# Order of the first loads, of the row scales and of the bias tables in a fused decoder step

## The edit

The loads of `ident` and `g_pre` go first, on a semaphore of their own; then come the nine tiles of x and the large weight load of the indexer projection, and then the other constants and the page table. The row scales are computed in two groups, tiles 0 to 3 and tiles 4 to 8, so there are two square roots instead of one. ScalarE's squares of tiles 4 to 7 each have a copy of a first-group tile's left half behind them. For tiles 4 to 8 ScalarE copies both halves, and VectorE only scales. The two bias tables and the page indices are made after the transposes, with the wait for the remaining constants in front of them.

```diff
@@ -336,6 +336,8 @@
 
         before = nc.snapshot_sems()
         s_const = sem("s_const")
+        s_first = sem("s_first")
+        s_hC = sem("s_hC")
         s_x = [sem(f"s_x{t}") for t in range(NT + 1)]
         s_w = [sem(f"s_w{n}") for n in range(2)]
         s_wsm = sem("s_wsm")
@@ -487,16 +489,18 @@
                          (relc[:, 0:TD, :], i["rel_bias"][0:TD].rearrange("(o b) h -> o b h", o=1).to_broadcast([NS, TD, H])),
                          (relc[:, TD:TD + 1, :], i["rel_bias"][NB - 1:NB].rearrange("(o b) h -> o b h", o=1).to_broadcast([NS, 1, H])),
                          (grow, i["g_pre"].to_broadcast([P, D_MODEL]))]
-                for dst, src in loads:
+                loads = [loads[0], loads[-1]] + loads[1:-1]
+                for n, (dst, src) in enumerate(loads):
+                    if n == 2:
+                        for t in range(NT + 1):
+                            x_t = i["x_prompt"][0, t * P:(t + 1) * P, :] if t < NT else i["x_sample"].rearrange("b t d -> (b t) d")
+                            sp.dma_start(xt[0:rows(t), t, :], x_t).then_inc(s_x[t], 16)
+                        sp.dma_start(Wq[:, :, 0:NIDX - H], w_v[:, :, C_QI:C_QI + NIDX - H]).then_inc(s_w[0], 16)
                     dst = dst if isinstance(dst, bass.AP) else dst[tuple(slice(None) for _ in src.shape)]
-                    sp.dma_start(dst, src).then_inc(s_const, 16)
+                    sp.dma_start(dst, src).then_inc(s_first if n < 2 else s_const, 16)
                 for g in range(2):
                     src = i["page_table"][4 * g:4 * g + 4, :].rearrange("b (n o) -> (b n) o", o=1)
                     sp.dma_start(ptab[:, g:g + 1], src).then_inc(s_const, 16)
-                for t in range(NT + 1):
-                    src = i["x_prompt"][0, t * P:(t + 1) * P, :] if t < NT else i["x_sample"].rearrange("b t d -> (b t) d")
-                    sp.dma_start(xt[0:rows(t), t, :], src).then_inc(s_x[t], 16)
-                sp.dma_start(Wq[:, :, 0:NIDX - H], w_v[:, :, C_QI:C_QI + NIDX - H]).then_inc(s_w[0], 16)
                 sp.dma_start(Wq[:, :, NIDX - H:NIDX], w_v[:, :, C_DT:C_DT + H]).then_inc(s_wsm, 16)
                 sp.dma_start(W[:, 1], w_v[:, :, 0:512]).then_inc(s_w[1], 16)
                 sp.dma_start(ptI[:, :], i["page_table"].rearrange("(o b) n -> o (b n)", o=1).to_broadcast([P, BD * NPAGE])).then_inc(s_table_in, 16)
@@ -604,32 +608,34 @@
 
             @block.tensor
             def _(pe):
-                pe.wait_ge(s_const, 18 * 16)
-
-                pe.matmul(ps[0:H, 6, 0:384], relb[:, :], hots[:, 0:384], start=True, stop=True)
-                for t in range(TD):
-                    ins = pe.matmul(ps[:, 7, H * t:H * t + H], hots[:, 384 + P * t:512 + P * t], relb[:, :], start=True, stop=True)
-                ins.then_inc(s_bias_sums, 1)
+                pe.wait_ge(s_first, 32)
                 for t in range(NT + 1):
                     m, pair = rows(t), 2 * (t % 4)
-                    if t == 3:
-                        pe.wait_ge(s_bias_tables, 2)
                     pe.wait_ge(s_xn, t + 1)
                     if t >= 4:
                         pe.wait_ge(s_hA, t - 3)
-                        pe.wait_ge(s_hB, t - 3)
+                        pe.wait_ge(s_hB, min(4, t - 3))
+                    if t == NT:
+                        pe.wait_ge(s_hC, 1)
                     for k in range(KT):
                         ins = pe.transpose(ps[:, pair + k // 4, (k % 4) * m:(k % 4 + 1) * m],
                                            xt[0:m, t, k * P:(k + 1) * P], ident[0:m, 0:m])
                     ins.then_inc(s_xT, 1)
                 pe.wait_ge(s_hA, NT + 1)
-                pe.wait_ge(s_hB, NT + 1)
+                pe.wait_ge(s_hC, NT - 3)
+                pe.wait_ge(s_const, 16 * 16)
+                pe.matmul(ps[0:H, 6, 0:384], relb[:, :], hots[:, 0:384], start=True, stop=True)
+                for t in range(TD):
+                    ins = pe.matmul(ps[:, 7, H * t:H * t + H], hots[:, 384 + P * t:512 + P * t], relb[:, :], start=True, stop=True)
+                ins.then_inc(s_bias_sums, 1)
                 pe.wait_ge(s_w[0], 16)
                 pe.wait_ge(s_wsm, 16)
 
                 def idx_transposes(t):
                     m = rows(t)
                     pe.wait_ge(s_rope, 5 * (t + 1))
+                    if t == 0:
+                        pe.wait_ge(s_bias_tables, 2)
                     if t >= 2:
                         pe.wait_ge(s_idx_T_out, 2 * (t - 1))
                     if t < NT:
@@ -849,20 +855,33 @@
             @block.scalar
             def _(act):
                 act.wait_ge(s_ini, 1)
-                for t in range(NT + 1):
+                def square(t):
                     m = rows(t)
                     act.wait_ge(s_x[t], 16)
                     if t >= 2:
                         act.wait_ge(s_sq, t - 1)
                     nc.scalar.activation(relu[t % 2][0:m, :], xt[0:m, t, :], ACT.Square,
                                          accum_out=ss[0:m, t:t + 1]).then_inc(s_sq, 1)
-                act.wait_ge(s_ms, 2)
-                nc.scalar.activation(rstd, rec, ACT.Sqrt).then_inc(s_sqrt, 1)
-                for t in range(NT + 1):
+
+                def hT_half(t, a, done):
                     m = rows(t)
                     act.wait_ge(s_xT, t + 1)
-                    nc.scalar.copy(hT[:, 0:4, t * P:t * P + m],
-                                   ps[:, 2 * (t % 4), 0:4 * m].rearrange("p (k r) -> p k r", k=4)).then_inc(s_hA, 1)
+                    nc.scalar.copy(hT[:, 4 * a:4 * a + 4, t * P:t * P + m],
+                                   ps[:, 2 * (t % 4) + a, 0:4 * m].rearrange("p (k r) -> p k r", k=4)).then_inc(done, 1)
+
+                for t in range(4):
+                    square(t)
+                act.wait_ge(s_ms, 2)
+                nc.scalar.activation(rstd[:, 0:4], rec[:, 0:4], ACT.Sqrt).then_inc(s_sqrt, 1)
+                for t in range(4, NT + 1):
+                    square(t)
+                    if t < NT:
+                        hT_half(t - 4, 0, s_hA)
+                act.wait_ge(s_ms, 4)
+                nc.scalar.activation(rstd[:, 4:NT + 1], rec[:, 4:NT + 1], ACT.Sqrt).then_inc(s_sqrt, 1)
+                for t in range(4, NT + 1):
+                    hT_half(t, 0, s_hA)
+                    hT_half(t, 1, s_hC)
 
                 def idx_evac(t):
                     m = rows(t)
@@ -1024,40 +1043,47 @@
                     rws = slice(DH * (1 - par), DH * (1 - par) + DH)
                     V.memset(q_rows[rws], 0.0).then_inc(s_idx_zero, 1)
                 V.memset(DTR[:, :, :], 0.0).then_inc(s_dtr_zero, 1)
-                dve.wait_ge(s_const, 18 * 16)
+                dve.wait_ge(s_first, 32)
+
+                def row_scales(n, a, b):
+
+                    dve.wait_ge(s_sq, b)
+                    V.tensor_scalar(ms[:, a:b], ss[:, a:b], 1.0 / D_MODEL, EPS, ALU.mult, ALU.add).then_inc(s_ms, 1)
+                    dve.wait_ge(s_ms, 2 * n + 1)
+                    V.reciprocal(rec[:, a:b], ms[:, a:b]).then_inc(s_ms, 1)
+                    dve.wait_ge(s_sqrt, n + 1)
+                    V.tensor_tensor(tmpn[:, a:b], rstd[:, a:b], rstd[:, a:b], ALU.mult).then_inc(s_nw, 1)
+                    dve.wait_ge(s_nw, 4 * n + 1)
+                    V.tensor_tensor(tmpn[:, a:b], tmpn[:, a:b], ms[:, a:b], ALU.mult).then_inc(s_nw, 1)
+                    dve.wait_ge(s_nw, 4 * n + 2)
+                    V.tensor_scalar(tmpn[:, a:b], tmpn[:, a:b], -0.5, 1.5, ALU.mult, ALU.add).then_inc(s_nw, 1)
+                    dve.wait_ge(s_nw, 4 * n + 3)
+                    V.tensor_tensor(rstd[:, a:b], rstd[:, a:b], tmpn[:, a:b], ALU.mult).then_inc(s_nw, 1)
+                    dve.wait_ge(s_nw, 4 * n + 4)
+
+                def normalise(t):
+
+                    m = rows(t)
+                    V.scalar_tensor_tensor(xt[0:m, t, :], xt[0:m, t, :], rstd[0:m, t:t + 1], grow[0:m, :],
+                                           ALU.mult, ALU.mult).then_inc(s_xn, 1)
+
+                row_scales(0, 0, 4)
+                for t in range(4):
+                    normalise(t)
+                    if t:
+                        dve.wait_ge(s_xT, t)
+                        V.tensor_copy(hT[:, 4:8, (t - 1) * P:t * P], ps[:, 2 * t - 1, :].rearrange("p (k r) -> p k r", k=4)).then_inc(s_hB, 1)
+                dve.wait_ge(s_xT, 4)
+                V.tensor_copy(hT[:, 4:8, 3 * P:4 * P], ps[:, 7, :].rearrange("p (k r) -> p k r", k=4)).then_inc(s_hB, 1)
+                row_scales(1, 4, NT + 1)
+                for t in range(4, NT + 1):
+                    normalise(t)
+                dve.wait_ge(s_const, 16 * 16)
                 for u in range(4):
                     V.tensor_scalar(pidx[:, u:u + 1], ptab[:, u // 2:u // 2 + 1], 2.0, float(u % 2), ALU.mult, ALU.add).then_inc(s_pidx, 1)
                 dve.wait_ge(s_bias_sums, 1)
                 V.tensor_copy(gnear[:, :], ps[0:H, 6, 0:384]).then_inc(s_bias_tables, 1)
```

(28 more changed lines are left out.)

## The computation

```python
def rmsnorm(x, g):
    xf = x.astype(jnp.float32)
    y = xf * lax.rsqrt(jnp.mean(xf * xf, axis=-1, keepdims=True) + EPS)
    return (y * g.astype(jnp.float32)).astype(x.dtype)
...
    h = rmsnorm(x, g_pre)
    q, k, v, ga, qi, ki, wi, z, xbc, dt = split_proj(h @ w_in)
...
    qi = apply_rope(qi.reshape(B, T, N_IDX_HEADS, D_IDX), cos[:, None, :], sin[:, None, :])
    ki = apply_rope(ki, cos, sin)
    wi = wi * (N_IDX_HEADS ** -0.5)
...
    bias = jnp.swapaxes(rel_bias.astype(jnp.float32)[rel_bucket(dist)], -1, -2)
    logits = jnp.einsum('bthd,btkhd->bthk', q.astype(jnp.float32), ksel.astype(jnp.float32)) * (HEAD_DIM ** -0.5) + bias
```

## Where the time went without the edit

| what | value |
|---|---|
| time, median of 3 (lowest to highest) | 1184.43 us (1180.74 to 1189.01) |
| the profiled execution: its time, its span | 1186.28 us, 1184.5 us |
| TensorE matmul busy | 1013.0 us (86% of the span) |
| VectorE busy | 787.1 us (66%) |
| ScalarE busy | 463.8 us (39%) |
| GpSimd busy | 267.6 us (23%) |
| matmuls of the indexer projection start | 45.98 us after the span's start |
| TensorE, VectorE, ScalarE busy from 0 to 40 us | 10.94, 13.17, 15.38 us |
| DMA share and rate, 10 to 20 us | 0.98, 367 GB/s |
| DMA share and rate, 20 to 30 us | 1.05, 347 GB/s |

### One profiled run, no edit

The page is one execution under the profiler, slowest core; times in us unless marked ns, Lnnn a source line. Parts: engine busy times, 40 slices in busy tenths (PEclk is TensorE's granted clock), DMA queues, the critical chain, the costliest instruction groups (busy, mean ns, idle before and its releaser), DMA issues. The chain is left out here.

```text
span 1184.5 us, 13609 instructions
## 1 busy us (share of the span) xinstructions
PE 1013.0 (86%) x4655; PEld 540.2 (46%) x4655; DVE 787.1 (66%) x1609; ACT 463.8 (39%) x783; POOL 267.6 (23%) x271
## 2 busy tenths in 40 slices
PE   1899757899999998979999856778886899799997
PEld 0677324444444444345445433445564443454442
DVE  1512695589888989976996347998975674633322
ACT  4112663346665666035553245456652110300000
POOL 0000000000000000022443226987741787000000
PEclk9999898999999999989999975799997999779999
DMA  8200303101303122133010484665549566542211
GB/s 276 78 4 5 143 5 142 72 27 45 110 35 109 41 103 69 40 125 108 37 46 27 98 278 126 194 179 145 147 129 305 160 182 198 177 147 72 71 40 40
DMA packets 66693, 128.40 MB, mean 108 GB/s; under 512 B 10357, under 2 KB 27181, under 8 KB 66117
## 3 DMA queue, kind: packets, MB, share of 16 engines
q1 hardware_dynamic: 55108, 85.31, 21.5%
q0 software_dynamic: 11520, 42.29, 12.1%
HBM read 103.23 MB, written 24.35 MB: 108 GB/s over the span
## 5 line engine op out<-in xcount | busy, mean ns | idle before, releaser
L763 PE MATMUL ps<-WA,hT 128*128 128x512 f32 x512 | 222.5, 597 | 0.2 <-ACTq L927 0.2
L1163 DVE TENSOR_SCALAR_CACHE_REDUCE R<-scores,bracket 128x384 f16<-128x384 f32 (+2 forms) x192 | 169.0, 942 | 1.1
L763 PEld LDWEIGHTS ps<-WA,hT 128*128 128x128 f32 x512 | 97.5, 191 | 122.5 <-issue 122.2
L591 POOL TENSOR_TENSOR WK<-WK,pt 128x512 f16<-128x512 f16 x32 | 46.2, 1455 | 388.1 <-DVE WK L1207 388.1
L945 ACT ACTIVATE XB<-XB,bracket 32x4100 f16<-32x4100 f32 x32 | 118.6, 3707 | 0.0
L814 PE MATMUL ps<-hT,WA 128*128 128x512 f32 x256 | 113.9, 600 | 0.0
L1485 POOL DMA_INDIRECT hT<-in_cache_v,row_index x64 | 69.9, 1092 | 27.1 <-issue 12.8
L1485 POOL DMA_INDIRECT hT<-in_cache_k,row_index x64 | 70.0, 1093 | 20.4 <-POOLq L1271 9.5
L814 PEld LDWEIGHTS ps<-hT,WA 128*128 128x128 f32 x256 | 48.1, 193 | 57.8 <-issue 57.6
L2217 DVE TENSOR_SCALAR rope_sb<-rope_sb 128x1 f32<-128x1 f32 (+2 forms) x11 | 1.7, 153 | 96.0 <-ACT R L1961 94.6
L654 PE MATMUL ps<-WA,hT 128*128 128x296 f32 x256 | 65.0, 413 | 0.4 <-ACT hT L864 0.4
(11 more groups left out here) (379 smaller groups left out, 1711.6 us busy)
## 6 DMA issues: line engine op xcount, KB each, us to landing
WA<-in_w_in SPq DMA_DIRECT2D x7, 2048.0 KB, 8.8
XB<-in_x_prompt SPq DMA_DIRECT2D x16, 512.0 KB, 8.1
out_proj<-QIT SPq DMA_DIRECT2D x32, 256.0 KB, 2.0
QIT<-out_proj SPq DMA_DIRECT2D x32, 256.0 KB, 4.1
XB<-out_proj SPq DMA_DIRECT2D x6, 1024.0 KB, 9.7
xbc_t<-R SPq DMA_DIRECT2D x8, 528.0 KB, 2.8
out_y_prompt<-R SPq DMA_DIRECT2D x8, 512.0 KB, 2.9
XB<-xbc_t SPq DMA_DIRECT2D x1, 2560.0 KB, 12.1
```

The source lines that it names most:

```text
L591: nc.gpsimd.tensor_tensor(OBV[par][:, 1, :, :].rearrange("p c (b t) -> p c b t", t=TD), OB[par].rearrange("p c (b t) -> p c b t", t=TD), p ...
L763: ins = pe.matmul(ps[0:m, t % 3, :], hT[:, k, t * P:t * P + m], W[:, buf, k, :], start=(k == 0), stop=(k == KT - 1))
L1163: V.tensor_scalar(junk[:, offs[n]:offs[n] + L], SC[:, offs[n]:offs[n] + L], mid[:, k:k + 1], None, ALU.is_ge, ALU.add, accum_out=cnt[:, k: ...
```

## Measured

New time over old: 0.9944, so faster.

The kernel takes 1178.43 us after the change (median of 20 runs, 1172.47 to 1181.96) and 1183.31 us before it (20 runs). The ratio is 0.9944, with a 95% interval of 0.9929 to 0.9958: faster by about half a per cent. The 20 times of the changed kernel lie in two groups: six from 1172.47 to 1174.16 us and fourteen from 1177.75 to 1181.96 us. The profiled execution took 1179.0 us, with a span of 1177.2 us, and so belongs to the upper group.

A forecast was written before the change was run, and what follows sets the result against it. Loads, squares, scaling and transposes were taken to bound the projection's start, with TensorE gapless from there; their chain put it at 37.5 against 45.98 us, 8.5 us less, and the kernel at 1176.0 us, range 1168 to 1184.

The forecast's parts named there:

- its sum: Ahead of the indexer projection: chain of loads, squares, roots, scalings, transposes and bias matmuls, ending at 37.5 against 45.98 us.
- TensorE runs without a gap from the projection on, so what is saved ahead of it reaches the end: Indexer projection: only 0.4 us of TensorE idle time over all of it, so time saved ahead should reach the end.
- The x loads go out at 1.3 us, and the first square starts at 7.5: Kernel start: x loads issued near 1.3 instead of 9.34 us; first square 6.2 us after issue, near 7.5.
- The early loads bring the first scaling from 28.84 to 14.1 us, and about half of that is used up again: Row scaling: starts at 14.1 us; VectorE's waits for last square, second root and moved tables use up about half.
- A second square root costs a second table load: Second group's row scales: another root with its table load, again 2.36 us, from 24.2 to 26.5 us.
- The last copies end at 34.4, and the projection starts at 37.5: Before the projection: last transposes and copies 34.4; bias matmuls' 1.77 us weight loads and 1.28 us idle give 37.5.
- From the projection on the lead stays: From the indexer projection to the end: the 8.5 us saved ahead of it should reach the end.
- The way to a slower kernel: the constants and small columns come too late: Ahead of the projection: constants queue behind 6.5 MB, projection starts later than 46 us, about 1189 us; slower by over 1%: 0.04.

## Looking back

### Why the prediction was right, and where its sum was off

**The outcome and its main cause.** The prediction was 1176.0 us, 8.4 us below the 1184.43 us that the kernel before had then, within a range of 1168 to 1184; the kernel takes 1178.43 us against 1183.31, or 4.9 us less, ratio 0.9944 (0.9929 to 0.9958). The cause is the order of the loads. SyncE issues them one behind the other, and in the kernel before the 18 ahead of x took from 0.76 to 9.34 us, 0.48 us each. With two ahead, x goes out at 1.66 us and the first square of x starts at 9.18 us instead of 15.54, and with it the whole start of the kernel. With the new load order alone (and the bias tables behind the transposes, which it needs) the ratio was 0.9962 (0.9943 to 0.998); with everything but the load order it was 0.9998 (0.998 to 1.0016). By these, the two groups of row scales with ScalarE's copies are worth nothing measurable on the old order. On top of the new order they add about 0.0018 of the time, or 2 us (0.9962 against 0.9944), and the intervals overlap.

**TensorE runs without a gap from the projection on, so what is saved ahead of it reaches the end.** For the projection this held: it has 0.0 us of idle time in the changed kernel's trace. Behind it TensorE does wait, 33.4 us for ScalarE in the matmuls of the indexer's scores alone, yet the lead was not lost there: it is 4.49 us behind the projection's first two tiles, 4.5 us at the start of the wide projections (231.3 against 235.8 us), and 4.4 us still at 710 us (710.5 against 714.9). In the six other traces it moved by up to 1.6 us either way on this stretch. In the profiled pair it grows to 7.3 us, all of it from 715 us on. All seven later traces, whatever their start, gain 1.8 to 2.5 us between 715 and 870 us against this one execution of the kernel before, so that part is more likely this execution being long there than a gain of the change.

**The x loads go out at 1.3 us, and the first square starts at 7.5.** It started at 9.18. The loads went out at 1.66 us, where the third load of the kernel before stood too, and the first tile took 6.22 us from there to the end of ScalarE's wait (7.88), where it had taken 14.25 - 9.34 = 4.91 us before. I had taken the old latency over. In six traces with two loads ahead it was 5.40 to 6.43 us, and 4.25 us with all 18 put back ahead; why is open. Everything up to the copy of tile 3's left half was late by about the same amount: predicted 22.3, measured 24.06.

**The early loads bring the first scaling from 28.84 to 14.1 us, and about half of that is used up again.** The scaling started at 15.79, 13.05 us earlier, and the projection 7.16 us earlier, so about half was used up. But it was not all the loads' to begin with: with the new load order alone the first scaling came 7.12 us earlier (21.72) and the projection 5.34 us earlier (40.64). The other 6 us of the first lead came from scaling after four squares instead of nine. Beside the kernel with the new load order alone 4.5 of them were left when the last scaling ended (33.24 against 37.76), 2.5 at the end of the last copies (36.34 against 38.80) and 1.8 at the projection: they went in the wait for the second group and in the slower transposes and bias matmuls of the next steps.

**A second square root costs a second table load.** It did not. The sum had the second group's scaling start 2.36 us behind the last square, as in the kernel before, where one such load is in that time. The first root's table load stood at 13.46 us for 1.28 us. The squares of tiles 4 to 8 followed the root without another, and the second root ran at 26.14 us without one, so the second group's first scaling came at 27.19 us: 1.51 us after the last sum of squares was read out (25.68 us), instead of the 2.36 us of the sum. The Trainium skill, "ScalarE: Activation LUTs", section "Table sets: the hidden batching unit", says that cheap functions are in every table set and names relu, copy, identity and abs. That a square needs no load behind a root is shown by this trace, at 14.87 us.

**The last copies end at 34.4, and the projection starts at 37.5.** They ended at 36.34 and it started at 38.82. This is the step that left something out, TensorE's clock, though the time stayed within the range. The sum took over transposes from the kernel before, where TensorE was never idle for long once it had begun. The split makes it wait 4.50 us for the second group; the granted clock of the stretch behind was 0.51, which is 1.2 GHz, and a tile's eight transposes came every 1.71 us instead of every 1.24, the pace of the scaling that the sum took. With extra transposes in that gap the clock was 1.00 and the 40 transposes took 5.45 us instead of 6.95. The shorter bias matmuls (2.4 us between their start and the projection's, against the 3.05 of the sum) gave 0.7 us back.

**From the projection on the lead stays.** Here the clock took most. In the profiled execution of 1179.0 us it was at 1.2 GHz again from about 37 to 44 us; the first 64 matmuls took 18.85 us instead of 16.21, and the lead fell from 7.16 to 4.49 us. With both of TensorE's gaps filled by extra transposes they took 16.21 us and the lead was 9.19 us. But whether this second low stretch comes differs from execution to execution: in another execution of the very same program, of 1172.91 us and with no gap filled, it was absent and the lead was 8.48 us. So the traces show what the lower clock costs in these tiles, and not that filling keeps it away.

That is the 8.5 us which the prediction had summed up, and it is in part luck: in that execution the first square came 0.9 us later than the sum had it (8.36), the last copies ended 1.3 us later (35.66), and from there to the projection it took 1.2 us less. The prediction's 1176.0 itself lies between the two groups into which the 20 times fall, 1172.47 to 1174.16 and 1177.75 to 1181.96 us. That these groups, with medians of 1173.4 and 1178.9 us, are the executions without and with the stretch fits two traces, one of each, and was not shown for the others. The mean granted clocks of the executions do not settle it: they are 0.930 to 0.939 in the lower group and 0.926 to 0.935 in the upper, and a stretch of 7 us at half the clock would move them by about 0.003, an estimate (3.5 of 1177 us). Nor is it the whole difference: of the 6.1 us between the two traced executions 1.35 were there when the projection started and 4.0 behind its first two tiles; the rest arises behind 870 us. Filling the gaps is no proven gain: run side by side, the filled kernel took 1173.2 us and the change 1173.39.

The Trainium skill, "TensorE: Matmul & The Clock Gate", section "Part 1: The HAM clock gate (the "warmup" mystery)", puts it so: "the default state is throttled, and activity releases the throttle." For the first low stretch the traces agree: a wait of 4.50 and of 5.00 us between tiles 3 and 4 went with a granted clock of 0.51 and 0.60 from 27 to 34 us, and with extra transposes in the gap, which left a wait of 1.45 to 1.93 us, it was 1.00 in two traces and 0.76 in a third. For the second they do not settle it: with the new load order alone no wait of TensorE was over 0.7 us from 27 us on, and the clock was still 0.61 from 40 to 44 us.

**The way to a slower kernel: the constants and small columns come too late.** It did not happen. The bias matmuls at 36.44 us waited for ScalarE's copies. VectorE's page indices, which have the same wait for the constants in front of them, ran at 33.17 us, right behind the scaling and without idle time; so the constants were there at least 3.3 us before TensorE asked for them. The projection, which also waits for the small dt columns, followed the bias matmuls without a wait.

### What to carry to other kernels

Issue first what the first long chain of work needs, on a semaphore of its own, and let small constants follow: 18 loads instead of two ahead of the first rows made the first square 6.4 us later here. When a step is split so that TensorE can start earlier, look at what it does between the halves. Here a wait of 4.5 to 5.0 us in the middle went with the lower clock for the work behind it in all three traces that had it, and where the clock was low at the start of the next stage, that start overstated the gain: 7.16 us at the projection's start, 4.49 us two tiles further on. Read the gain there. And take more than one trace when the times of one program form two groups.

### What the runs showed of the hardware

- The granted clock in the profile reads 1.00 from the start, yet the first 16 transposes took 3.68 us in the kernel before and 3.43 in the changed one, against 1.06 to 1.09 us for eight later on. That is 0.21 to 0.23 us for a transpose against 0.14: TensorE starts slow, though the rows name no low clock there.
- The clock can also be low at the projection without a gap of some us ahead: with the load order alone TensorE never idled for more than 0.7 us between 27 and 40 us, and the clock was 0.61 from 40 to 44 us. In the four later traces whose projection was at 1.00 its first 64 matmuls took 16.21 us each time (16.18 in the kernel before); in the three with a low stretch there, 17.90 to 18.85 us.
- The first tile of x took 5.40 to 6.43 us from issue to the end of the wait with two loads ahead of it (six traces), and 4.91 and 4.25 us with 18 ahead (two traces).
- Square and Sqrt shared one table: one load of 1.28 us served 2 roots and 5 squares.
